# First projection weight block in two transfers, with half-groups first and more unused products at the start

## The chip, the cores and the metric

The kernel runs on one core of a Trainium2 chip. The metric is the device time of one execution in microseconds (us). The program of before was timed three times: 1450.96, 1452.91 and 1454.89 us, with a median of 1452.91. One further execution was profiled; its own time is 1458.39 us and its span, from the first to the last instruction, is 1456.7 us.

The engines are named as in the profile: PE is TensorE (PEld its weight loads), DVE is VectorE, ACT is ScalarE, POOL is GpSimd and SP is SyncE, which here issues most of the transfers. A name with a q (SPq, ACTq) is that engine's sequencer, which issues transfers and waits.

## The reference

One inference step of a decoder trunk with two layers, for a prompt of 256 tokens and for 8 samples of 4 new tokens each (288 rows of 1024 float32 numbers in all). Layer 0 mixes tokens by two kinds of sparse attention that share one input projection; layer 1 by a gated short convolution. A mixture of 32 experts, two for each token, follows each mixer, with a layer norm behind each part. The change touches only the beginning of layer 0:

```python
qa, ka, va, qb, kb, vb, qi, ki, wi = jnp.split(x @ w_in, ATTN_SPLITS, axis=-1)   # w_in: 1024 x 2888
...
y = jnp.concatenate([ya, yb], axis=-1) @ w_out
...
xp = layer_norm(alpha * xp + hp, ln_g[layer, 0], ln_b[layer, 0])
...
xp = layer_norm(alpha * xp + hier_moe(xp, *moe_w), ln_g[layer, 1], ln_b[layer, 1])
```

## The kernel before

Each engine has its own program, written out in order; engines wait for each other through counting semaphores. The start of the program is this.

SyncE issues, in order: the first constants (with the identity matrix for transposes), x of the prompt, x of the samples, and then the input projection's weights in seven column blocks (`W_BLOCKS`), with the second constants between the first block and the second. Block 0 holds the 512 columns of the indexer's queries (`qi`), block 1 has 72 columns, the others 512 or 256. A block lies in memory as 8 chunks of 128 rows of the 1024, so that a chunk is one step of the contraction. Three buffers (`WIN`) take the blocks in turn: block 3 goes to the buffer of block 0, once the four groups of block 0 are done (`proj_psum`).

VectorE clears a tile (`ACC`) at the very start. TensorE multiplies this tile with itself four times into a bank that nobody reads (`idle_products`, line 1300, called at line 1309): unused products of 128x512, while x is still under way. Then it waits for the constants and for x, and transposes x (`transpose_x`, line 1278) in three steps of tokens and two halves of the columns. There are two banks for the halves, and each half-step waits until ScalarE has evacuated the one before the last (`xT_evac`, line 656). After the sixth evacuation TensorE begins with the projection.

`project_in(g)` computes one of 27 groups (`PROJ`): it waits for the weight block where a new one begins, and for the evacuation of an older group from its bank (`proj_evac`), and then accumulates 8 matmuls, one for each chunk, in one bank. For groups 0 to 3 these are 128x288 (line 1331). Behind group 0 stands one matmul for the table of position biases (`bias_table`, line 1283). ScalarE copies it, sends it to memory (`store_table`) and from there GpSimd loads it back in shifted form; group 3 waits for that copy (`tab_sb`). From group 8 on the indexer's score matmuls (line 1350) stand between the groups.

After the projection come attention for the prompt, cache keys and values for the samples, the output projection, the norm, and then for each layer 32 experts, whose weights (three transfers of 2 MB each) go through three buffers. Before the conv layer TensorE waits for the conv state (`ld_state`), which ScalarE's queue has loaded in two transfers.

Of the kernel before, what the change touches and what calls it, by code (L numbers as in the profile page):

```python
# [28 lines left out]
DC = D // 128  # L29
# [35 lines left out]
PROJ = ([(0, 128 * c, 128, QI + c, None, None) for c in range(4)]  # L65
        + [(1, 0, 64, KI, None, None)] + [(1, 64, 8, None, t, 640) for t in range(3)]
        + [(2, 128 * c, 128, QA + c, None, None) for c in range(4)]
        + [(3, 128 * c, 128, KA + c, None, None) for c in range(4)]
        + [(4, 0, 512, None, t, 0) for t in range(3)]
        + [(5, 128 * c, 128, QB + c, None, None) for c in range(4)]  # L70
        + [(6, 0, 128, KB, None, None)] + [(6, 128, 128, None, t, 512) for t in range(3)])
# [38 lines left out]
def build(nc, t):  # L110
    with ExitStack() as ctx:
        build_in(nc, t, ctx)


def build_in(nc, t, ctx):
    def sem(name):
        return ctx.enter_context(nc.semaphore(name))
# [53 lines left out]
    WIN = [att(DC, 512) for _ in range(3)]  # L171
# [46 lines left out]
    SCW = X[NS:NS + 19, 2, :]  # L218
    LNR = [X[64 + 32 * p:65 + 32 * p, 2, :] for p in range(2)]

    bank = [ctx.enter_context(nc.psum_tensor(f"bank{i}", [128, 512], F32)) for i in range(8)]
# [16 lines left out]

    ld_const, ld_x, ld_small, ld_rb, ld_ln, ld_pt, ld_wout = (sem("ld_" + n) for n in ("const", "x", "small", "rb", "ln", "pt", "wout"))
    ld_win = [sem(f"ld_win{k}") for k in range(3)]  # L240
    st_rows, st_out, st_tab, ld_bias, ld_state = (sem(n) for n in ("st_rows", "st_out", "st_tab", "ld_bias", "ld_state"))
    dve_own = sem("dve_own")
    rb_zero, rb_set, tab_psum, tab_sb = (sem(n) for n in ("rb_zero", "rb_set", "tab_psum", "tab_sb"))
    xT_psum, xT_evac, proj_psum, proj_evac = (sem(n) for n in ("xT_psum", "xT_evac", "proj_psum", "proj_evac"))
# [39 lines left out]
    def wait(eng, s, value):  # L284

        if isinstance(value, int) and value <= 0:
            return
        eng.wait_ge(s, value)
# [39 lines left out]
    def proj_bank(g):  # L328
        return 4 + g % 4 if g < P_MOBA else 6 + g % 2
# [22 lines left out]
    def _(sp):  # L352
        w_in = t["w_attn_in"][0].rearrange("(c p) n -> p c n", p=128)
# [3 lines left out]
        for k, (lo, n) in enumerate(W_BLOCKS):  # L357
            if k >= 3:
                sp.wait_ge(proj_psum, PROJ_END[k - 3])
            sp.dma_start(WIN[k % 3][:, :, 0:n], w_in[:, :, lo:lo + n]).then_inc(ld_win[k % 3], 16)  # L360
            if k == 0:
                sp.dma_start(AC, t["consts"][:, C_STAY:C_END]).then_inc(ld_rb, 16)
        sp.dma_start(WOUT, t["w_attn_out"][0].rearrange("(c p) n -> p c n", p=128)).then_inc(ld_wout, 16)
# [133 lines left out]
        for j, i in enumerate(STEPS):  # L497
            lo, n = TILES[i]
# [154 lines left out]
    def _(act):  # L653
# [149 lines left out]
        def experts(layer):  # L803
# [33 lines left out]
            for i, (_, n) in enumerate(TILES):  # L837
                nc.scalar.activation(X[0:n, i, :], X[0:n, i, :], ACT.Copy, scale=ALPHA).then_inc(x_alpha, 1)
# [31 lines left out]
        def row_stats(layer):  # L870

            for j, i in enumerate(STEPS):
                n, m = TILES[i][1], 3 * (3 * layer + j)
                x, junk, col = X[0:n, i, :], YG[0:n, 2 * j, :], slice(i, i + 1)
                act.wait_ge(y_used, 6 * layer + 2 * j + 2)
                nc.scalar.activation(junk, x, ACT.Identity, accum_out=LSUM[0:n, col]).then_inc(ln_part, 1)
                act.wait_ge(ln_part, m + 1)
                nc.scalar.activation(LMEAN[0:n, col], LSUM[0:n, col], ACT.Copy, scale=-1.0 / D).then_inc(ln_part, 1)
                act.wait_ge(ln_part, m + 2)
                nc.scalar.activation(junk, x, ACT.Square, bias=LMEAN[0:n, col], accum_out=LSQ[0:n, col]).then_inc(ln_part, 1)  # L880
                act.wait_ge(ln_part, m + 3)
                nc.scalar.activation(VE[0:n, col], LSQ[0:n, col], ACT.Copy, scale=1.0 / D, bias=EPS).then_inc(ln_stat, 1)  # L882
# [1 line left out]
        route(0)  # L884
        experts(0)

        act.dma_start(SCW[0:16, :], t["state_conv"].rearrange("l b w d -> (l b w) d")).then_inc(ld_state, 16)
        act.dma_start(SCW[16:19, :], t["conv_w"][0]).then_inc(ld_state, 16)
        row_stats(0)
        act.wait_ge(cv_in_T, 1)  # L890
        copy(SCT, bank[7][:, 0:DC * 19].rearrange("p (c n) -> p c n", c=DC)).then_inc(cv_in, 1)
# [1 line left out]
        for j in range(DC):  # L893
            k = j % 2
# [378 lines left out]
    def _(pe):  # L1273
        mm = nc.tensor.matmul

        def tr(out, in_, n):

            return nc.tensor.transpose(out, in_, ID[0:n, 0:n] if n is not None else ID[CAP:2 * CAP, CAP:2 * CAP])  # L1278


        def bias_table():
            pe.wait_ge(ld_rb, 32)
            mm(bank[7][0:17, 0:TABLE_W], RB[0:33, :], OH[0:33, :], start=True, stop=True).then_inc(tab_psum, 1)
# [12 lines left out]
        def idle_products(out, n):  # L1296

            acc = ACC.rearrange("p a n -> p (a n)")
            for _ in range(n):
                mm(out[:, :], acc[:, 0:128], acc, start=True, stop=True)  # L1300
# [5 lines left out]
                mm(out[:, :], ID, x[:, 0:512], start=True, stop=True)  # L1306

        pe.wait_ge(rb_set, 1)
        idle_products(bank[0], 4)
        pe.wait_ge(ld_const, 16)  # L1310
        pe.wait_ge(ld_x, 32)
        transpose_x(0)

        pe.wait_ge(xT_evac, 6)
        def project_in(g):
            load, lo, n, chunk, tile, _ = PROJ[g]
            if g == 0 or PROJ[g - 1][0] != load:
                pe.wait_ge(ld_win[load % 3], 16 * (load // 3 + 1))
            wait(pe, proj_evac, g - 3 if g < P_MOBA else g - 1)
            w = WIN[load % 3][:, :, lo:lo + n]  # L1320
            out = bank[proj_bank(g)]
            for c in range(DC):
                if (tile, n) == (2, 512):
                    for r in range(4):
                        last = mm(out[NS * r:NS * r + NS, 0:n // 4], XT[:, c, SEQ:NTOK], w[:, c, n // 4 * r:n // 4 * (r + 1)],
                                  start=c == 0, stop=c == DC - 1)
                elif chunk is None:
                    tok, rows = TILES[tile]
                    last = mm(out[0:rows, 0:n], XT[:, c, tok:tok + rows], w[:, c, :], start=c == 0, stop=c == DC - 1)
                else:  # L1330
                    last = mm(out[0:n, 0:NTOK], w[:, c, :], XT[:, c, :], start=c == 0, stop=c == DC - 1)  # L1331
            last.then_inc(proj_psum, 1)

        def keys_to_tokens(g):
            (lo, n), part = TILES[g // 2], g % 2
# [10 lines left out]
        def index_scores(i):  # L1346
            qt, h = i // HI, i % HI
            p, n = 64 * (h % 2), 128 * (qt + 1)
            wait(pe, idx_relu, i - 3)
            mm(bank[i % 4][:, 0:n], QKVT[p:p + 64, QI + h // 2, 128 * qt:128 * qt + 128], QKVT[p:p + 64, KI, 0:n],  # L1350
               start=True, stop=True).then_inc(idx_psum, 1)
# [20 lines left out]
        def values(u):  # L1372
            h, qt = u // 2, u % 2
            pe.wait_ge(att_Tevac, u + 1)
            if u % 4 == 0:
                wait(pe, att_Oevac, u // 4 - 1 if u <= 2 * HA else u // 4)
            col = 64 * h if h < HA else 512 + 64 * ((h - HA) // (HB // KVB))
            out = bank[o_bank(u)][64 * (h % 2):64 * (h % 2) + 64, 128 * qt:128 * qt + 128]
            for kt in range(qt + 1):
                last = mm(out, V[:, kt, col:col + 64], PTB[:, u % 2, kt, :], start=kt == 0, stop=kt == qt)  # L1380
            last.then_inc(att_O, 1)

        def unit(u):
# [5 lines left out]
            if u >= 1:  # L1389
                if u - 1 == 2 * HA:  # L1390
                    pe.wait_ge(proj_evac, P_END)
                values(u - 1)

        for g in range(P_MOBA):
            if g == 3:
                pe.wait_ge(tab_sb, 1)
            project_in(g)
            if g == 0:
                bias_table()
            if g == P_IDX:  # L1400
                pe.wait_ge(proj_evac, P_KI)
            if P_IDX <= g < P_IDX + HI:
                index_scores(2 * (g - P_IDX))
                index_scores(2 * (g - P_IDX) + 1)
        pe.wait_ge(idx_relu, 2 * HI)
        for g in range(2):
            last = mm(bank[3][:, 8 * g:8 * g + 8], REP[0:NS, 128 * g:128 * g + 128], V[0:NS, 2, 640:648], start=True, stop=True)
# [4 lines left out]
        for k in range(P_END - P_MOBA):  # L1412
            project_in(P_MOBA + k)
            if k == 0:
                pe.wait_ge(proj_evac, P_VA)
                pe.wait_ge(w_mat, 2)
            unit(2 * k)
            unit(2 * k + 1)
# [83 lines left out]
        for g in range(2):  # L1502
            last = mm(bank[7][0:NS, 0:NK_S], WM[:, g, :], RIS[g], start=g == 0, stop=g == 1)
# [212 lines left out]
        pe.wait_ge(ld_wout, 16)  # L1716
        mix_and_route(0, YT, WOUT)
        experts(0)
        pe.wait_ge(ld_state, 32)
        for c in range(DC):  # L1720
            last = nc.tensor.transpose(bank[7][:, 19 * c:19 * c + 19], SCW[:, 128 * c:128 * c + 128], ID[NS:NS + 19, NS:NS + 19])
        last.then_inc(cv_in_T, 1)
# [6 lines left out]
        for j in range(DC):  # L1729
# [4 lines left out]
            for part in range(3):  # L1734
                w = WC[3 * half + part]
                for c in range(DC):
                    last = mm(bank[3 * (j % 2) + part][:, 0:NTOK], w[:, c, 128 * (j % 4):128 * (j % 4) + 128], XT[:, c, :],  # L1737
                              start=c == 0, stop=c == DC - 1)
# [3 lines left out]
        for c in range(DC):  # L1742
            last = tr(bank[6 + c // 4][0:18, 128 * (c % 4):128 * (c % 4) + 128], UL[:, c, :], 128)
# [35 lines left out]
```

## Time and profile before

| | |
|---|---|
| timed runs | 1450.96, 1452.91, 1454.89 us |
| profiled execution: time, span | 1458.39 us, 1456.7 us |
| mean granted TensorE clock | 0.936 |
| PE busy | 1287.9 us (88%) |
| DVE, ACT, POOL busy | 327.6, 258.3, 120.7 us |
| read and written | 474.85 MB, 22.52 MB: 341 GB/s over the span |

A busy share tells how long an engine had work, and not whether anyone waited for it. The chain of waits does: it begins at the last instruction and goes back, step by step, to what released it. The timeline lists instructions of one kind that follow each other as one row. A matmul of float32 numbers appears as two records, each with a weight load of its own; so 16 records are 8 matmuls. Ends of matmuls are modelled, so that the start of one record and of the next tell its length better than its duration does. The views of stretches print the granted share of TensorE's clock: 1.00 is 2.4 GHz and 0.50 is 1.2 GHz.

### The profile page before, as it was taken

How to read it: one execution, taken by the hardware profiler on the slowest of the kernel's cores; microseconds unless marked ns; L12 is line 12 of the kernel's file. 1: busy time of each engine (PE TensorE's matmuls, PEld its weight loads, DVE VectorE, ACT ScalarE, POOL GpSimd, SP SyncE). 2: the span in 40 equal slices, each digit the busy share in tenths (PEclk: the TensorE clock that was granted, in tenths of full speed). 3: DMA queues.
4: the chain of work that ended last, by engine and by line, in shares of the span. 5: the costliest groups of instructions: out<-in, count | busy, mean ns of one | idle time of the engine just before them, and what ended most of it. 6: DMA issues, size and time to landing. Idle time of an engine off the chain costs nothing.

```text
span 1456.7 us, 14981 instructions
## 1 busy us (share of the span) xinstructions
PE 1287.9 (88%) x5832; PEld 581.2 (40%) x5832; DVE 327.6 (22%) x1087; ACT 258.3 (18%) x569; POOL 120.7 (8%) x168
## 2 busy tenths in 40 slices
PE   8999989899888898988967998989988899899882
PEld 5756545433333333333325774433333333233220
DVE  0052545412111111111004224421111111111004
ACT  1123521211111111111113001021211111111113
POOL 2201210100000001000000000001000100000001
PEclk9999999899999999999988998999999999999996
DMA  7951548599999999999979224549999999999982
GB/s 209 233 190 32 156 145 341 232 394 418 421 420 420 421 420 419 421 420 420 418 269 387 88 101 190 192 186 421 418 423 420 420 422 419 421 420 421 419 336 101
DMA packets 94941, 474.30 MB, mean 326 GB/s; under 512 B 16147, under 2 KB 21827, under 8 KB 78484
## 3 DMA queue, kind: packets, MB, share of 16 engines
q1 hardware_dynamic: 82700, 456.65, 77.9%
q0 software_dynamic: 11104, 13.80, 3.7%
q10 hardware_dynamic: 1064, 2.86, 0.7%
q8 instruction: 48, 0.79, 0.2%
q14 instruction: 25, 0.20, 0.0%
HBM read 474.85 MB, written 22.52 MB: 341 GB/s over the span
## 4 chain that ended last, share of the span: by engine, by line
PE 45%; DMA 38%; SPq 8%; DVE 5%; ACT 1%; issue 1%; POOL 0%; POOLq 0%; ACTq 0%; DVEq 0%
DMA mem<-w_exp_up 35%; PE bank L1615 9%; PE bank L1612 7%; SPq L411 7%; PE bank L1737 7%; PE bank L1331 5%; PE bank L1627 4%; PE bank L1493 4%; PE bank L1278 3%; ACT mem L656 1%; PE bank L1306 1%; DVE mem L1228 1%; PE bank L1563 1%; DMA mem<-w_attn_in 1%; PE bank L1362 1%
## 5 line engine op out<-in xcount | busy, mean ns | idle before, releaser
L1615 PE MATMUL bank<-mem 128*64 128x512 f32 x1024 | 494.4, 639 | 87.6 <-DMA mem<-w_exp_up 87.6
L1612 PE MATMUL bank<-mem 128*64 128x512 f32 x1024 | 504.2, 642 | 3.0 <-ACT mem L656 3.0
L1615 PEld LDWEIGHTS bank<-mem 128*64 128x64 f32 x1024 | 144.9, 147 | 348.6 <-issue 219.0
L656 ACT COPY mem<-bank 64x512 f32<-64x512 f32 (+7 forms) x351 | 168.9, 503 | 543.8 <-PE bank L1627 194.5
L1627 PE MATMUL bank<-mem 128*64 128x512 f32 x1024 | 240.3, 601 | 2.1 <-DVE mem L1200 2.1
L1195 DVE TENSOR_TENSOR mem<-mem,bank 64x512 f32<-64x512 f32 x64 | 44.2, 691 | 608.4 <-ACT mem L659 608.4
L1612 PEld LDWEIGHTS bank<-mem 128*64 128x64 f32 x1024 | 141.1, 147 | 74.0 <-issue 65.1
L659 ACT ACTIVATE mem<-bank 64x512 f32<-64x512 f32 x64 | 37.7, 589 | 585.0 <-PE bank L1615 585.0
L1278 PE MATMUL bank<-mem 128*128 128x128 f32 (+4 forms) x790 | 108.4, 268 | 20.6 <-ACT mem L656 4.7
L1278 PEld LDWEIGHTS bank<-mem 128*128 128x128 f32 (+4 forms) x790 | 80.3, 156 | 114.7 <-issue 97.9
L1627 PEld LDWEIGHTS bank<-mem 128*64 128x64 f32 x1024 | 70.3, 137 | 120.9 <-issue 114.5
L1737 PE MATMUL bank<-mem 128*128 128x288 f32 x384 | 94.8, 411 | 0.7 <-ACT mem L656 0.7
L595 POOL DMA_INDIRECT mem<-x_rows,mem x32 | 32.6, 1018 | 700.1 <-DVE mem L1146 673.2
L1737 PEld LDWEIGHTS bank<-mem 128*128 128x128 f32 x384 | 73.8, 193 | 21.5 <-ACT mem L656 1.0
L1331 PE MATMUL bank<-mem 128*128 128x288 f32 (+1 forms) x288 | 78.8, 431 | 1.9 <-DMA mem<-w_attn_in 1.9
L1200 DVE COPY mem<-bank 128x256 f32<-128x256 f32 x64 | 27.2, 425 | 199.4 <-PE bank L1278 199.2
L1331 PEld LDWEIGHTS bank<-mem 128*128 128x128 f32 (+1 forms) x288 | 55.6, 198 | 21.6 <-issue 4.2
L1493 PE MATMUL bank<-mem 128*128 128x512 f32 x128 | 60.7, 630 | 0.6 <-ACT mem L656 0.6
L602 POOL DMA_INDIRECT y_rows<-mem x32 | 32.2, 1005 | 228.9 <-ACT mem L656 228.9
L1306 PE MATMUL bank<-mem 128*128 128x512 f32 x64 | 40.1, 780 | 4.2 <-ACT mem L882 4.2
L1635 PEld LDWEIGHTS bank<-mem 128*128 128x128 f32 (+1 forms) x192 | 26.6, 191 | 28.7 <-issue 26.4
L1493 PEld LDWEIGHTS bank<-mem 128*128 128x128 f32 x128 | 25.4, 204 | 30.3 <-issue 29.3
(190 smaller groups left out, 637.5 us busy)
## 6 DMA issues: line engine op xcount, KB each, us to landing
mem<-w_exp_gate SPq DMA_DIRECT2D x64, 2048.0 KB, 32.4
mem<-w_exp_up SPq DMA_DIRECT2D x64, 2048.0 KB, 31.4
mem<-w_exp_down SPq DMA_DIRECT2D x64, 2048.0 KB, 35.3
mem<-w_conv_in SPq DMA_DIRECT2D x6, 2048.0 KB, 19.1
mem<-w_attn_in SPq DMA_DIRECT2D x5, 2048.0 KB, 17.1
mem<-w_attn_out SPq DMA_DIRECT2D x1, 4096.0 KB, 16.4
mem<-cache_k_a SPq DMA_DIRECT2D x16, 256.0 KB, 2.6
mem<-y_rows SPq DMA_DIRECT2D x8, 512.0 KB, 5.9
```

The costliest lines, as they stand in the source:

```text
L411: sp.dma_start(WG[k], t["w_exp_gate"][layer, e].rearrange("(p c) f -> p c f", c=DC)).then_inc(ld_wg[k], 16)
L656: return nc.scalar.copy(out, in_)
L659: return nc.scalar.activation(out, in_, ACT.Silu)
L1195: V_.tensor_tensor(h, h, bank[2 + k][CAP:2 * CAP, :], ALU.mult).then_inc(h_done, 1)
L1278: return nc.tensor.transpose(out, in_, ID[0:n, 0:n] if n is not None else ID[CAP:2 * CAP, CAP:2 * CAP])
L1306: mm(out[:, :], ID, x[:, 0:512], start=True, stop=True)
L1331: last = mm(out[0:n, 0:NTOK], w[:, c, :], XT[:, c, :], start=c == 0, stop=c == DC - 1)
L1493: last = mm(bank[2 * i + half][0:n, :], rows, w[:, c, 512 * half:512 * half + 512], start=c == 0, stop=c == DC - 1)
L1612: mm(out[0:CAP, :], x[:, c, :], wg[:, c, :], start=c == 0, stop=c == DC - 1)
L1615: last = mm(out[CAP:2 * CAP, :], x[:, c, :], wu[:, c, :], start=c == 0, stop=c == DC - 1)
L1627: last = mm(out[CAP * half:CAP * half + CAP, :], h[:, f, :], wd[:, f, 512 * half:512 * half + 512], start=f == 0, stop=f == FC - 1)
L1737: last = mm(bank[3 * (j % 2) + part][:, 0:NTOK], w[:, c, 128 * (j % 4):128 * (j % 4) + 128], XT[:, c, :], start=c == 0, stop=c == DC - 1)
```

## The change

The first weight block is loaded in two transfers of four chunks each. The first half has a semaphore of its own, which the conv state's two transfers use again much later (`ld_win0_state`), so that the wait there is for 48. TensorE issues nine unused products before it waits for x and one more after the last evacuation of the transposed x. Then it takes chunks 0 to 3 of group 0 and of group 1, which wait for the first half alone, and then chunks 4 to 7 of group 0, the bias table, and chunks 4 to 7 of group 1. The other groups are as before.

```diff
-            sp.dma_start(WIN[k % 3][:, :, 0:n], w_in[:, :, lo:lo + n]).then_inc(ld_win[k % 3], 16)
+            for cs in (slice(0, DC // 2), slice(DC // 2, DC)) if k == 0 else (slice(0, DC),):
+                sp.dma_start(WIN[k % 3][:, cs, 0:n], w_in[:, cs, lo:lo + n]).then_inc(ld_win0_state if cs.stop < DC else ld_win[k % 3], 16)
...
-        act.dma_start(SCW[0:16, :], t["state_conv"].rearrange("l b w d -> (l b w) d")).then_inc(ld_state, 16)
-        act.dma_start(SCW[16:19, :], t["conv_w"][0]).then_inc(ld_state, 16)
+        act.dma_start(SCW[0:16, :], t["state_conv"].rearrange("l b w d -> (l b w) d")).then_inc(ld_win0_state, 16)
+        act.dma_start(SCW[16:19, :], t["conv_w"][0]).then_inc(ld_win0_state, 16)
...
-        idle_products(bank[0], 4)
+        idle_products(bank[0], 9)
...
-        def project_in(g):
+        def project_in(g, chunks=range(DC)):
             load, lo, n, chunk, tile, _ = PROJ[g]
-            if g == 0 or PROJ[g - 1][0] != load:
+            if load == 0:
+                pe.wait_ge(*((ld_win[0], 16) if DC - 1 in chunks else (ld_win0_state, 16)))
+            elif PROJ[g - 1][0] != load:
                 pe.wait_ge(ld_win[load % 3], 16 * (load // 3 + 1))
...
-            for c in range(DC):
+            for c in chunks:
...
-            last.then_inc(proj_psum, 1)
+            if DC - 1 in chunks:
+                last.then_inc(proj_psum, 1)
...
+        idle_products(bank[0], 1)
+        for g in range(2):
+            project_in(g, range(0, DC // 2))
         for g in range(P_MOBA):
             if g == 3:
                 pe.wait_ge(tab_sb, 1)
-            project_in(g)
+            project_in(g, range(DC // 2, DC) if g < 2 else range(DC))
...
-        pe.wait_ge(ld_state, 32)
+        pe.wait_ge(ld_win0_state, 48)
```

In the order of TensorE's instructions the first place is the start. Before, with the products (128x512) and the first transposes:

```order
L1272 UNCONDITIONAL_BRANCH [waits barrier_Pool_Activation_PE_DVE_SP_release]
L1300 MATMUL bank<-mem 128x512 [waits rb_set]
L1300 MATMUL bank<-mem 128x512 x3
L1278 MATMUL bank<-mem 128x128 [waits ld_x,ld_const]
L1278 MATMUL bank<-mem 128x128 x7
```

On the same engine, in the same place, after the change (all lines are one further down):

```order
L1273 UNCONDITIONAL_BRANCH [waits barrier_Pool_Activation_PE_DVE_SP_release]
L1301 MATMUL bank<-mem 128x512 [waits rb_set]
L1301 MATMUL bank<-mem 128x512 x8
L1279 MATMUL bank<-mem 128x128 [waits ld_x,ld_const]
L1279 MATMUL bank<-mem 128x128 x7
```

Five products have come in ahead of the instruction that waits for x. The second place on TensorE is the end of the transposes and the first groups. Before, the wait for the last evacuation stands at the first matmul of group 0 (L1331), together with that for the weights:

```order
L1278 MATMUL bank<-mem 128x128 [waits xT_evac]
L1278 MATMUL bank<-mem 128x128 x3
L1331 MATMUL bank<-mem 128x288 [waits ld_win0,xT_evac]
L1331 MATMUL bank<-mem 128x288 x7
L1283 MATMUL bank<-mem 17x388 [waits ld_rb]
L1331 MATMUL bank<-mem 128x288 x16
```

On TensorE in the same place after the change, where L1334 is the matmul of the groups and L1284 that of the bias table:

```order
L1279 MATMUL bank<-mem 128x128 [waits xT_evac]
L1279 MATMUL bank<-mem 128x128 x3
L1301 MATMUL bank<-mem 128x512 [waits xT_evac]
L1334 MATMUL bank<-mem 128x288 [waits ld_win0_state]
L1334 MATMUL bank<-mem 128x288 x3
L1334 MATMUL bank<-mem 128x288 [waits ld_win0_state]
L1334 MATMUL bank<-mem 128x288 x3
L1334 MATMUL bank<-mem 128x288 [waits ld_win0]
L1334 MATMUL bank<-mem 128x288 x3
L1284 MATMUL bank<-mem 17x388 [waits ld_rb]
L1334 MATMUL bank<-mem 128x288 [waits ld_win0]
```

One product now has the wait for the last evacuation, four matmuls of each of two groups follow with the wait for the first half, and the bias table stands behind 12 matmuls of the projection instead of 8. The third place is SyncE's start. Before:

```order
L354 DMA mem<-consts 128x512
L355 DMA mem<-x_prompt 128x2x1024
L356 DMA mem<-x_sample 32x1024
L360 DMA mem<-w_attn_in 128x8x512
L362 DMA mem<-consts 128x780
L360 DMA mem<-w_attn_in 128x8x72
```

On SyncE after the change:

```order
L354 DMA mem<-consts 128x512
L355 DMA mem<-x_prompt 128x2x1024
L356 DMA mem<-x_sample 32x1024
L361 DMA mem<-w_attn_in 128x4x512 x2
L363 DMA mem<-consts 128x780
L361 DMA mem<-w_attn_in 128x8x72
```

The transfers ahead of the block are where they were; the ones behind it are one issue later.

## Rows read from the trace of the kernel before

**Rows 1.** The page: chain that ended last, shares of the span by engine.

```profile
PE 45%; DMA 38%; SPq 8%; DVE 5%; ACT 1%; issue 1%; POOL 0%; POOLq 0%; ACTq 0%; DVEq 0%
```

**Rows 2.** Chain of waits, 180 to 420 us: start, length (us), what.

```profile
192.59 0.78 SPq L342
199.47 6.37 DMA mem<-cache_v_b
...
370.80 7.93 SPq L411
378.77 31.87 DMA mem<-w_exp_up
```

**Rows 3.** Chain of waits, 0 to 60 us.

```profile
2.32 11.69 DMA mem<-w_attn_in
14.01 0.14 issue
14.14 6.92 PE bank L1331 x16
21.07 0.75 PE bank L1283 x2
21.82 15.86 PE bank L1331 x64
37.68 5.45 PE bank L1329 x48
43.13 6.07 PE bank L1331 x16
...
49.63 4.08 PE bank L1331 x16
```

**Rows 4.** Timeline of PE, start: start, length, instructions, idle before and its releaser.

```profile
1.61 5.95 PE L1300 MATMUL bank<-mem 128*128 128x512 f32 x8 [1.61 <-DVE mem L911]
8.99 1.06 PE L1278 MATMUL bank<-mem 128*128 128x128 f32 x8 [1.43 <-DMA mem<-x_sample]
10.29 1.94 PE L1278 MATMUL bank<-mem 32*128 32x32 f32 x16 [0.24 <-ACT mem L656]
```

**Rows 5.** Timeline of ACT: the last evacuations of the transposed x.

```profile
11.83 1.07 ACT L656 COPY mem<-bank 128x512 f32<-128x512 f32 x2 [0.32 <-PE bank L1278]
```

**Rows 6.** Stretches: length, busy time (records) of PE, PEld, DVE, ACT, POOL, clock, DMA share, GB/s.

```profile
2.00:6.00 4.00, 4.00 (x5) 1.45 (x5) 0.00 (x0) 1.28 (x1) 0.07 (x1) 1.00 0.99 331
9.00:13.00 4.00, 2.93 (x24) 2.30 (x24) 0.00 (x0) 2.68 (x6) 0.00 (x0) 1.00 1.04 386
13.00:14.10 1.10, 0.00 (x0) 0.00 (x0) 0.00 (x0) 0.00 (x0) 0.00 (x0) 0.50 1.25 313
14.10:19.80 5.70, 5.66 (x12) 4.11 (x13) 0.00 (x0) 0.00 (x0) 0.00 (x0) 0.50 1.01 360
21.70:25.90 4.20, 4.20 (x18) 3.31 (x18) 0.00 (x0) 0.47 (x1) 0.00 (x0) 1.00 0.57 65
40.30:43.00 2.70, 2.70 (x26) 2.67 (x25) 0.00 (x0) 0.17 (x1) 2.70 (x5) 0.50 1.06 117
43.00:47.10 4.10, 4.10 (x12) 2.94 (x11) 0.00 (x0) 0.15 (x1) 2.26 (x4) 0.50 1.04 130
```

**Rows 7.** Timeline of PEld: weight loads of products (L1300), of full-speed 512-column matmuls (L1329).

```profile
4.33 0.34 PEld L1300 LDWEIGHTS bank<-mem 128*128 128x128 f32 x1 [0.52 <-issue]
5.18 0.34 PEld L1300 LDWEIGHTS bank<-mem 128*128 128x128 f32 x1 [0.52 <-issue]
6.04 0.26 PEld L1300 LDWEIGHTS bank<-mem 128*128 128x128 f32 x1 [0.52 <-issue]
6.54 0.19 PEld L1300 LDWEIGHTS bank<-mem 128*128 128x128 f32 x1 [0.24 <-issue]
...
82.43 0.19 PEld L1329 LDWEIGHTS bank<-mem 128*128 128x128 f32 x1 [0.24 <-issue]
82.86 0.19 PEld L1329 LDWEIGHTS bank<-mem 128*128 128x128 f32 x1 [0.24 <-issue]
```

**Rows 8.** Transfers issued before 4 us: name, queue, count, size, us to landing.

```profile
mem<-w_attn_in SPq DMA_DIRECT2D x1, 2048.0 KB, 11.7
...
mem<-consts SPq DMA_DIRECT2D x1, 390.0 KB, 12.3
```

**Rows 9.** Timeline of SP's queue at the start.

```profile
1.81 0.47 SPq L356 DMA_DIRECT2D mem<-x_sample  x1
2.32 0.42 SPq L360 DMA_DIRECT2D mem<-w_attn_in  x1
2.79 0.87 SPq L362 DMA_DIRECT2D mem<-consts  x1
```

More of the change, by code:

```diff
@@ L240, in build_in @@
     ld_win = [sem(f"ld_win{k}") for k in range(3)]
-    st_rows, st_out, st_tab, ld_bias, ld_state = (sem(n) for n in ("st_rows", "st_out", "st_tab", "ld_bias", "ld_state"))
+    st_rows, st_out, st_tab, ld_bias, ld_win0_state = (sem(n) for n in ("st_rows", "st_out", "st_tab", "ld_bias", "ld_win0_state"))
     dve_own = sem("dve_own")
```

## The prediction

> **What bounds the kernel now.** I read the page's shares first, then the chain of waits from its beginning, then the order of time of TensorE's first 26 us, its weight loads alone, the landings of the first transfers, and the clock by stretches. The page says that the chain that ended last is TensorE for 45% and transfers for 38% [rows 1]. Late in the program it is expert weights: transfers of 2 MB follow each other and TensorE waits [rows 2]. The change is not there. At the front the reader should see that the chain goes through the first weight block: it is under way for 11.69 us, lands at 14.01, and from 14.14 on the chain is TensorE without a pause until 49.63 and beyond [rows 3]. So whatever moves the end of the first two projection groups moves all that follows.
>
> Three things set that end. TensorE has finished its four unused products by 7.56 and waits until 8.99 for x [rows 4]. The transposes and their evacuations then run until 11.83 + 1.07 = 12.90 [rows 5]. The weights come 1.1 us after that, at 14.01 [rows 3]. And the first group is slow: its eight matmuls (16 records, since each matmul of these numbers is recorded as two) take 6.92 us, where the same eight take 4.08 at 49.63 [rows 3]. The clock by stretches says why: granted in full until 13.0, 0.50 (1.2 of 2.4 GHz) from 13.0 to 19.8, in full after it [rows 6]. Before it fell, TensorE had done transposes alone since 8.99 and nothing after 10.29 + 1.94 = 12.2 [rows 4]. The slow clock thus costs 6.92 - 4.08 = 2.84 us.
>
> **The products.** The change issues nine before x instead of four. What does one cost? The weight loads show it: one record starts 0.85 us after the other (4.33, 5.18, 6.04), then 0.50 (6.54) [rows 7]. Later, with matmuls of 512 columns at full clock, the step is 0.43 (82.43, 82.86) [rows 7]. So the first products run at half speed, though the clock column prints 1.00 there [rows 6], and only from about 6.1 on at full speed. The eighth record starts at 6.54 + 0.43 = 6.97 and leaves the engine at 7.40. Five more products are ten records of 0.43, 4.3 us: TensorE comes to the transposes at 11.7. x was there at 8.99 at the latest [rows 4]. The transposes begin 11.7 - 8.99 = 2.7 us later. That is the main price of the change, and nothing covers it: TensorE runs in order, ScalarE's evacuations wait for it, and the projection waits for both.
>
> **Transposes, evacuation, the tenth product.** These cost what they cost now, 12.90 - 8.99 = 3.91 us, so the last evacuation ends at 15.6. The additional product stands behind the wait for that evacuation, as the order shows, so it too is on the path: about 0.13 from a release to the first matmul (14.01 to 14.14, [rows 3]) and 2 x 0.43 = 0.86. The first projection matmul starts at 15.6 + 0.13 + 0.86 = 16.6 instead of 14.14, 2.45 us later.
>
> **The two transfers.** The whole block lands at 14.01 today [rows 3, 8]. TensorE now asks for its first half at 16.6 and for the second after eight matmuls, at 20.7. Both have landed by then, so the split and the reordering of the chunks save nothing by themselves; they would if TensorE were ready before 14.0. What they cost is one more issue on SyncE, 0.42 to 0.47 us [rows 9], which pushes back the second constants and the blocks behind them. The constants were under way for 12.3 us from 2.79 on and are wanted by the bias table only at 21.07 today [rows 3, 8, 9]. That table now comes after 12 matmuls instead of 8, at about 22.7; its copy and its stores are ScalarE's, and the group that waits for it is two groups on. I cost all of this at nothing; uncovered it would be that half microsecond. A chunk costs the same in two pieces as in one: the accumulation goes on in its own bank, and the eight matmuls of a group need no more weight loads than before. The late wait for the conv state only counts 16 higher, by a transfer landed at the very start: nothing.
>
> **The clock.** This is the term that the trace of before doesn't show. Today the first group loses 2.84 us. In the new program the stretch without a product or projection is shorter: from 11.7 to 15.7, then 0.86 of product, against 7.56 to 14.14 today (6.6 us), in which the fall came at 13.0. If the full clock holds, two groups are 2 x 4.08 and the table 0.75 [rows 3], so they end at 16.6 + 8.16 + 0.75 = 25.5. Today they end at 21.82 plus a quarter of 15.86, 25.8. Sum: -0.3 us. If the clock falls, the loss lies between nothing and half of a fall as long as today's, (19.8 - 13.0)/2 = 3.4 us; the sum is then -0.3 to +3.1. Nearest is today's row; since the new stretch is shorter by more than a third and a product follows it, I take no fall, with little confidence.
>
> The Trainium skill has a rule that speaks against the change here: on its page "TensorE: Matmul & The Clock Gate", in "Part 4: PE-mode transpose", it says that transposes don't count as TensorE being busy in the way that matmuls do. The fall at 13.0, right after the transposes, agrees. By that rule the clock falls around 16, and the sum would be the second rival's below, not -0.3.
>
> **A later fall.** The groups of 8 columns (37.68, 5.45 us) are followed by 0.50 from 40.3 to 47.1, and the group at 43.13 takes 6.07 instead of 4.08 [rows 3, 6]. It moves by a few tenths with the work before it; it can go (-2.0) or grow by as much (+2.0). I take zero.
>
> **The sum** against the profiled execution (1456.7 us of span, 1458.39 with what lies around it): +2.45 for the late start, -2.84 for the clock, rounded as above to -0.3 at the end of the second group. That execution lies 5.5 us over the median of the three timed runs (1452.91), so I carry the difference, not its level: 1452.6 us. It passes to the end in full, since the cache loads, expert loads and SyncE's waits later in the chain are all released by work that has moved along [rows 2].
>
> **Rivals.**
> 1. *The clock holds* (the forecast): 1452.6, chance 0.50.
> 2. *The clock falls in the new place.* The transposes with the evacuation gap stand between the products and the projection as they do now, and one product of 0.86 us is little against 4.0 us. For it: the row of the fall at 13.0; against it: the shorter stretch. A fall half as long as today's costs 1.7 us, one as long 3.4: +1.4 to +3.1, 1454.3 to 1456.0, middle near 1454.5. Chance 0.34. By this the change gives nothing or costs a little.
> 3. *TensorE is ready when x lands, and the split pays.* This needs products at full speed from the start: 18 x 0.43 = 7.7 us from 1.6, ended at 9.4. Then the transposes start only 0.4 late, the projection at 9.4 + 3.91 + 1.0 = 14.3 at full clock, and ends at 23.2: -2.6 us, 1450.3; with the later fall gone too -4.6, 1448.3. Against it: the half-speed steps up to 6.04 [rows 7] are of the same products in the same place, with nothing changed before them. Chance 0.08.
> 4. *Slower for good: the products stay at half speed.* One mechanism, at the front: the rise of the clock near 6.1 comes later. Each microsecond later makes the products end half a microsecond later; never rising within them, nine take 18 x 0.85 = 15.3 and end at 17.0, 5.3 us beyond 11.7: +5.0, 1457.9. It is over 0.3% (4.4 us) only if the rise comes some 9 us later than in the row. Against it is that row. Chance 0.04.
>
> The rest, 0.04, I leave to what no row tells: another pattern of clock falls in the expert layers, either way.
>
> **How the numbers follow.** This kernel's runs can tell 0.3%, 4.4 us, from no change. Cases 1 and 2 (0.84) lie within it entirely, and most of case 3 and half of the rest too: 0.91. Faster by more than that is case 3 with the later fall gone, and a part of the rest: 0.04. Slower is case 4 and a part of case 2 with a late rise: 0.05. The three runs of before spread by 2 us on each side of their median; with that on the low side and case 2 on the high side the range is 1449.6 to 1456.9.
>
> **What would show it.** In the profile of the changed kernel: weight loads of the products until about 11.3 and the first transpose at 11.7 rather than at 9.0 (the main step); TensorE no longer idle for x or for weights, so no wait for the weight block in front of the first projection matmul, which starts at 16.6 behind a lone product; both halves landed by about 14.5; a granted clock of 1.00 from 6 to 26 if the clock holds, 0.50 beginning between 15 and 19 if it is rival 2; the copy of the second group at about 25.6 where it is now at 25.9. A first transpose at about 9.5 would make the main step wrong. The prediction as a whole would be wrong with a time outside of the band, which would need a difference in the expert layers larger than anything that the front can give.

## The result and the profile after

The changed kernel takes 1460.83 us (median of 21 runs, 1456.37 to 1470.49), the kernel before 1452.86 in the same comparison (21 runs, 1449.93 to 1460.91). The ratio is 1.0048, with a 95% interval of 1.0032 to 1.0064: 7 to 8 us slower, where I had forecast no change at 1452.6. The profiled execution of the changed kernel took 1464.27 us, with a span of 1462.6 us and a mean granted clock of 0.936.

The shares of the chain that ended last, from the page of the changed kernel, answer to [rows 1]:

```profile
PE 45%; DMA 39%; SPq 7%; DVE 5%; ACT 2%; issue 1%; POOL 0%; POOLq 0%; ACTq 0%; DVEq 0%
```

One point more of transfers says little. The chain of waits of the changed kernel from 0 to 70 us (start, length, what) is where the change is to be seen; it answers to [rows 3]:

```profile
1.61 10.99 PE bank L1301 x18
12.60 0.45 PE bank L1279 x4
...
16.37 1.13 PE bank L1301 x2
17.50 5.82 PE bank L1334 x24
23.32 0.75 PE bank L1284 x2
24.07 9.91 PE bank L1334 x40
33.98 0.02 issue
34.00 31.04 DMA mem<-w_attn_in
65.05 0.04 issue
65.09 5.11 PE bank L1334 x13
```

Before, the chain ran on TensorE without a pause from 14.14 on. Now it leaves TensorE at 33.98, the end of group 3, and goes through a weight transfer of 31.04 us: block 3, which is loaded into the buffer of block 0 as soon as group 3 is done. TensorE's order of time in the changed kernel (start, length, records, idle time before and its releaser) has the start, for [rows 4], and the place where that transfer is awaited:

```profile
1.61 10.99 PE L1301 MATMUL bank<-mem 128*128 128x512 f32 x18 [1.61 <-DVE mem L912]
12.43 1.04 PE L1279 MATMUL bank<-mem 128*128 128x128 f32 x8
...
16.37 1.13 PE L1301 MATMUL bank<-mem 128*128 128x512 f32 x2 [0.73 <-ACT mem L657]
17.34 5.98 PE L1334 MATMUL bank<-mem 128*128 128x288 f32 x24
23.25 0.82 PE L1284 MATMUL bank<-mem 33*17 33x388 f32 x2
...
37.92 4.56 PE L1332 MATMUL bank<-mem 128*128 128x8 f32 x48
42.42 5.52 PE L1334 MATMUL bank<-mem 128*128 128x288 f32 x16
47.86 0.49 PE L1354 MATMUL bank<-mem 64*128 64x128 f32 x4
...
61.36 0.49 PE L1354 MATMUL bank<-mem 64*128 64x128 f32 x4
65.09 3.16 PE L1334 MATMUL bank<-mem 128*128 128x288 f32 x7 [3.23 <-DMA mem<-w_attn_in]
```

The first transpose comes at 12.43, the projection at 17.34, the bias table at 23.25. At 61.85 TensorE has nothing left and waits 3.23 us for block 3. The stretches of the changed kernel (length, busy time of the five engines, granted clock, transfers' share, GB/s) answer to [rows 6]:

```profile
8.00:12.40 4.40, 4.40 (x11) 1.85 (x10) 0.00 (x0) 0.00 (x0) 0.00 (x0) 1.00 1.05 390
12.40:16.30 3.90, 2.95 (x25) 2.28 (x23) 0.00 (x0) 2.66 (x6) 0.00 (x0) 1.00 1.10 344
17.00:26.00 9.00, 9.00 (x36) 6.21 (x35) 0.00 (x0) 0.87 (x2) 0.00 (x0) 1.00 0.33 110
...
60.00:64.00 4.00, 1.85 (x10) 1.06 (x9) 0.70 (x2) 0.84 (x3) 0.00 (x0) 1.00 1.08 225
66.00:70.00 4.00, 4.00 (x11) 2.84 (x10) 0.00 (x0) 0.00 (x0) 0.00 (x0) 0.61 1.05 388
```

The clock holds through the transposes and the first groups (1.00). It is lowered behind the wait for block 3 (0.61 from 66 to 70): the group there takes 5.83 us instead of 4.15, which adds 1.7 us to the wait. What made block 3 late is on GpSimd's timeline in the changed kernel: 31.17 is where its loads of the bias table begin, released by the table's arrival in memory.

```profile
31.17 4.89 POOL L527 DMA_DIRECT2D mem<-bias_table  x8 [29.10 <-DMA bias_table<-mem]
```

The transfers that the changed kernel issues from 30 to 36 us (name, queue, count, size, us to landing):

```profile
mem<-bias_table POOLq DMA_DIRECT2D x8, 272.0 KB, 11.5
mem<-w_attn_in SPq DMA_DIRECT2D x1, 2048.0 KB, 31.0
```

Which queue moved packets in the meantime is told by the queues of the changed kernel (packets, MB, their time as a share of 16 engines' time), first from 34 to 40 us, where only one queue is listed, then from 46 to 52:

```profile
q0 software_dynamic: 250, 0.69, 104.8%
...
q0 software_dynamic: 184, 0.52, 56.9%
q1 hardware_dynamic: 188, 0.39, 47.3%
```

The software queue is GpSimd's, the hardware queue q1 SyncE's. For the first six microseconds after its issue no packet of block 3 moves at all (the first come after 42); all 16 engines are at work on GpSimd's loads. From 46 to 52 both share the engines about equally. The kernel before has the same three places, here on GpSimd's timeline, among the transfers issued from 33 to 36 us, and in TensorE's order of time:

```profile
28.54 4.91 POOL L526 DMA_DIRECT2D mem<-bias_table  x8 [26.46 <-DMA bias_table<-mem]
...
mem<-w_attn_in SPq DMA_DIRECT2D x1, 2048.0 KB, 29.3
...
63.06 4.15 PE L1331 MATMUL bank<-mem 128*128 128x288 f32 x16
```

The table's matmul came at 23.25 instead of 21.00, GpSimd's loads at 31.17 instead of 28.54, and block 3, issued at 34.00 instead of 33.69, landed at 65.05 instead of 62.97. Before, it landed 0.09 us ahead of its first use at 63.06. So it lands 2.1 us later, and TensorE asks for it 1.2 us sooner (61.85), in spite of its later start, since the trace of before had a slow first group and a longer fall of the clock from 40 us on. Together these are the wait.

The halves of block 0 landed 10.1 us after their issue (median of the two), some 4 us before the projection began, so neither was waited for, as the changed kernel's transfers from 0 to 4 us show for [rows 8]:

```profile
mem<-w_attn_in SPq DMA_DIRECT2D x2, 1024.0 KB, 10.1
...
mem<-consts SPq DMA_DIRECT2D x1, 390.0 KB, 10.5
```

### The profile page after: what moved, and what is told of

It is laid out like the page before. It is cut to its first block, busy times and chain, and to the rows that moved or that the text cites. A ratio compares the mean times of both kernels' runs of the same rounds, so it can differ in the third digit from the quotient of the medians.

```text
span 1462.6 us, 15006 instructions
## 1 busy us (share of the span) xinstructions
PE 1296.2 (89%) x5844; PEld 583.3 (40%) x5844; DVE 327.6 (22%) x1087; ACT 258.4 (18%) x569; POOL 120.4 (8%) x168
## 4 chain that ended last, share of the span: by engine, by line
PE 45%; DMA 39%; SPq 7%; DVE 5%; ACT 2%; issue 1%; POOL 0%; POOLq 0%; ACTq 0%; DVEq 0%
DMA mem<-w_exp_up 35%; PE bank L1622 9%; PE bank L1619 8%; SPq L412 7%; PE bank L1744 6%; PE bank L1500 4%; PE bank L1634 4%; PE bank L1334 4%; PE bank L1279 3%; DMA mem<-w_attn_in 2%; ACT mem L657 1%; PE bank L1307 1%; DVE mem L1229 1%; PE bank L1301 1%; PE bank L1570 1%
## 5 line engine op out<-in xcount | busy, mean ns | idle before, releaser
L1334 PE MATMUL bank<-mem 128*128 128x288 f32 (+1 forms) x288 | 77.0, 424 | 3.2 <-DMA mem<-w_attn_in 3.2
L1500 PE MATMUL bank<-mem 128*128 128x512 f32 x128 | 65.5, 670 | 0.6 <-ACT mem L657 0.6
L1334 PEld LDWEIGHTS bank<-mem 128*128 128x128 f32 (+1 forms) x288 | 54.6, 194 | 22.6 <-DMA mem<-w_attn_in 3.4
L1307 PE MATMUL bank<-mem 128*128 128x512 f32 x64 | 40.3, 785 | 3.7 <-ACT mem L883 3.7
```

The source lines that it names most:

```text
L1500: last = mm(bank[2 * i + half][0:n, :], rows, w[:, c, 512 * half:512 * half + 512], start=c == 0, stop=c == DC - 1)
```

## The experiments

Two theories stood after the result, and a third came up on the way. The table theory (T for short): the table's matmul now comes later, GpSimd's bias loads with it, they slow block 3, and TensorE waits for it. The late-start theory: ten products make the projection begin later, which passes to the end by itself. The later-falls theory (C): the trace of the changed kernel has two long falls of the clock between 214 and 248 us, where that of before has one short one (214 to 218), and those are the loss. Each ratio is to the kernel before, on the same chip.

**Hold the bias loads back.** GpSimd waits for block 3 before its loads.

```diff
 pool.wait_ge(ld_win[2], 16)
+pool.wait_ge(ld_win[0], 32)
```

> The changed kernel, with GpSimd's loads of the bias table held back until weight block 3 has landed. Theory T (the change pushed the bias table back by 2.25 us, so that GpSimd's loads of it fall on the reload of block 3, which lands at 65.05 us instead of 62.97 while TensorE now wants it about 1.3 us sooner): block 3 lands before 50 us, no pause of TensorE near 62 us, no fall of the clock at 65.7; 5 us less than the changed kernel, about 1455.8 or, where the early part's own gain of 1.3 us shows too, 1451.6. Rival P (the later start of the first projection is the price by itself): stays 0.4 to 0.5% above before, near 1460. Rival C (the difference is made after 200 us, by another pattern of clock falls): stays at or above 1457.

1457.19 us (12 runs), 1.0014 (0.9992 to 1.0035). On GpSimd's timeline of this kernel the loads begin at 41.99, released by block 3:

```profile
41.99 3.20 POOL L528 DMA_DIRECT2D mem<-bias_table  x5 [39.92 <-DMA mem<-w_attn_in]
```

Its transfer took 7.4 us (33.91 to 41.34) instead of 31.04, and the chain of waits stays on TensorE where it left it before (the group after the score matmul starts at once):

```profile
57.25 4.08 PE bank L1335 x16
61.32 0.42 PE bank L1355 x4
61.74 4.08 PE bank L1335 x16
```

That the bias loads make block 3 late is shown, and so is the wait: without them it is gone.

**Table first.** Table and its store ahead of the half-groups, the rest as changed.

```diff
+bias_table()
 for g in range(2):
     project_in(g, range(0, DC // 2))
...
-            if g == 0:
-                bias_table()
```

> The changed kernel, with the bias table's matmul and its copy ahead of the first projection groups instead of behind 12 of their matmuls. Theory T: the table's matmul comes at about 16.6 us instead of 23.25, GpSimd's loads start some 6 us sooner, block 3 lands at 58 to 61 us and TensorE doesn't wait for it; about 1452, the same as before or a little under. Rival P: the first projection starts still 0.75 us later, 1461. Rival C: 1457 or more.

1459.05 us (12 runs), 1.0035 (1.0019 to 1.0051). Table at 17.02, bias loads from 24.62, block 3 landed at 57.46, no wait at 58.49. So the wait went, but the time hardly did. This speaks against the table as the only cause. It doesn't show the late start either: the first matmul of the samples' values starts at 204.26 in this trace, and at 203.34 to 205.88 in the three of before. What its trace has behind that place is the two falls between 211 and 250 us.

**The products alone**, in the kernel before (nine, and one behind the transposes).

```diff
-idle_products(bank[0], 4)
+idle_products(bank[0], 9)
...
+idle_products(bank[0], 1)
```

> The kernel before with the products alone changed: nine before x and one after the last evacuation, the weight block in one transfer, group 0 whole and the table behind it. Theory T: the table comes after 8 matmuls at about 16.6 + 4.1 = 20.7 us, as in the kernel before (21.0), block 3 lands near 62.7; TensorE waits for it by 1 us at most: 1452 to 1454, within 0.1% of before. Rival P: as slow as the changed kernel, 1460. Rival C: 1457 or more.

1457.09 us (12 runs), 1.0022 (1.0005 to 1.0039). The projection starts at 16.70; the table at 20.68 and block 3 at 62.44 are as early as before, and there is no wait. About 3 us with no wait for block 3: the late start seems to cost something by itself, though the interval reaches almost to nothing.

**The split alone**: the changed kernel with four products, and none behind the transposes.

```diff
-idle_products(bank[0], 9)
+idle_products(bank[0], 4)
...
-idle_products(bank[0], 1)
```

> The changed kernel with four products again and none after the last evacuation: the split and the half groups alone. The first projection starts at 13.0 us instead of 14.14. Theory T: with the clock fallen as in the kernel before, 12 matmuls end at about 22 us, the table is 1 us later than before and block 3 lands near 64, 2 us after TensorE wants it: 1454 to 1457. If the clock stays up, the table comes at 19.1 and the time is 1450 to 1452. Rival P: no late start, so 1450 to 1452 in any case.

1455.67 us (12 runs), 1.0016 (0.9994 to 1.0037): not told from before. Its chain of waits shows both sides:

```profile
11.73 6.09 PE bank L1334 x24
...
18.57 9.91 PE bank L1334 x40
28.48 0.02 issue
28.50 31.46 DMA mem<-w_attn_in
```

The half-groups begin at 11.73, where the starts with the whole block come at 12.88 to 14.14, but then TensorE is so far ahead that it waits 3.55 us for block 3, which takes 31.46 again.

**The table late, in the kernel before.** Table and store behind group 1 instead of group 0, beside one more execution of the kernel before.

```diff
-            if g == 0:
+            if g == 1:
                 bias_table()
```

> The kernel before, unchanged, for a second trace. Theory T (the bias table's time, and not TensorE's own, sets when weight block 3 lands: 41.8 to 42.2 us behind the table's matmul in four traces of four different kernels): block 3 lands 42 us behind the table here too. In the first trace x, the weight block and so the first projection were 1.1 us later than in the other kernels' traces; if that was chance, the table comes at 17 to 20 us here instead of 21.00, block 3 at 59 to 62 instead of 62.97, and the whole early part is 1 to 3 us shorter. Rival C (the difference of the two kernels is made after 200 us): the early part as in the first trace.

> The kernel before with only the bias table moved: its matmul behind group 1 instead of behind group 0, and its copy and stores behind group 1's copy. No product, split or chunk is changed. Theory T: the table is 4 us later, block 3 lands 4 us later, TensorE waits for it and the clock falls in that wait: 4 to 6 us slower, ratio 1.003 to 1.004. Rivals P (the later start of the projection is the price) and C: nothing before the table moves, so no difference.

The execution of before took 1454.02 us. The kernel with the late table took 1452.05 us (12 runs), 0.9991 (0.9975 to 1.0008): no loss, and a miss. The table came at 22.55 and GpSimd's loads at 31.49, as meant. But block 3 had been issued at 31.36, ahead of them, and the transfers of this kernel from 30.5 us on show it landed after 22.0 us, at 53.31:

```profile
mem<-bias_table POOLq DMA_DIRECT2D x8, 272.0 KB, 17.3
mem<-w_attn_in SPq DMA_DIRECT2D x1, 2048.0 KB, 22.0
```

Its queues from 31 to 36 us have the block's packets ahead:

```profile
q1 hardware_dynamic: 553, 1.13, 67.8%
q0 software_dynamic: 23, 0.09, 5.3%
```

So it isn't the late table as such: it is which of the two stands first. In every kernel where the bias loads go first and nothing is held, the block lands 32.8 to 34.4 us after the first of them, whenever it was issued. Where the block goes first it is through sooner, and a later table costs nothing.

**The same hold in the kernel before, and in the split alone.**

> The kernel before with GpSimd's loads of the bias table held back until block 3 has landed. Theory T: block 3 lands near 41 us and TensorE never waits for it; where the kernel before is held by it in its ordinary executions, 1 to 3 us faster (0.998 to 0.9993); where, as in the first trace, it lands just in time, no difference. Rivals P and C: no difference.

> Split and half groups with four products and no tenth, as in e4, with GpSimd's loads of the bias table held back until block 3 has landed. In e4 TensorE was 6.4 us ahead of the first trace of before at 43 us and lost 5 of them to the wait for block 3 and the clock's fall behind it. Theory T: it keeps them: 4 to 6 us less than e4, 1450 to 1452, ratio to before 0.996 to 0.999. Rival C: as e4, 1.0016.

1451.96 us, 0.9987 (0.9966 to 1.0008), and 1449.95 us, 0.9986 (0.9963 to 1.0010), 12 runs each. Before gains nothing that can be told, as it hardly waits. The split without products and without the wait has the lowest median of all, 5.7 us under the split with it (on another chip), but that it beats the kernel before is not shown.

**Are the later falls the cause?** The changed kernel again, and with two unused products between projection and experts, which move what follows.

```diff
 project(0, 0, YT, WOUT)
+idle_products(bank[1], 2)
```

> The changed kernel, unchanged, once more, for a second trace and for times beside the next run. Of its first trace 5 to 6 us lie between 205 and 290 us, in two falls of the clock of 6.8 us each that the traces of before (two), e1, e3, e6, e7 and e8 don't have; the first 205 us are 2.3 to 4.9 us longer than in the two traces of before. Theory T (the early part alone is the cause, and the later falls were chance): no such falls in this trace, the early part 207 to 209 us, a time near 1456 in the profile and a median 4 to 5 us above before. Theory T+C (the later early part brings the work of that stage where the clock falls in most executions): the two falls again, and the median 6 to 8 above before.

> The changed kernel with two unused products (2 x 0.86 us) behind the first half of the output projection's first tile, at about 208 us, ahead of the stage in which the clock fell twice. They cost 1.7 us of TensorE and shift what follows by as much. Theory T+C: the two falls are gone, 6.6 us less, so about 5 us faster than e9. Theory T: the falls were chance; 0 to 2 us slower than e9.

1459.89 us (12 runs), 1.0042 (1.0021 to 1.0062), and 1463.69 us (10 runs), 1.0063 (1.0039 to 1.0086). The falls are gone in the trace of the second, and it isn't faster (the added products themselves were expected to cost 1.7). Beside them, a single run each of two earlier kernels:

> e2 once more, for a second trace. There block 3 landed at 57.5 us and TensorE didn't wait for it, but the two falls between 205 and 250 us stood in the trace as in that of the changed kernel, and its median was 1.0035. Theory T+C: the two falls again, the stage from the sample values to the first expert 81 us long. Theory T: 74 to 76 us, as in before.

> The kernel before for a third trace. Both theories: no double fall between 205 and 250 us, the stage from the sample values to the first expert 74 to 76 us long, the early part 203 to 206 us.

1456.62 us, this time without falls, and 1454.23 us. In stretches, first the profiled changed kernel, then a further execution of it (e13, below), then the kernel before:

```profile
211.00:218.00 7.00, 7.00 (x49) 4.28 (x46) 3.81 (x14) 1.14 (x4) 0.00 (x0) 0.85 0.01 2
242.00:250.00 8.00, 8.00 (x14) 3.21 (x13) 4.18 (x19) 0.69 (x3) 0.00 (x0) 0.71 1.04 436
```

```profile
211.00:218.00 7.00, 7.00 (x47) 3.62 (x48) 3.81 (x14) 1.14 (x4) 0.00 (x0) 1.00 0.01 2
242.00:250.00 8.00, 7.64 (x41) 3.92 (x40) 4.17 (x26) 1.49 (x6) 0.00 (x0) 1.00 1.04 444
```

```profile
211.00:218.00 7.00, 7.00 (x33) 4.09 (x26) 3.12 (x13) 1.14 (x4) 0.00 (x0) 0.76 0.01 2
```

The same program has the falls in one execution and not in another, 81.13 against 74.45 us from the first sample-value matmul to the first expert matmul (before: 74.5 to 75.8 in three traces), and both executions are slower than before. The theory falls as the main cause; how often the two falls come in either kernel, four traces against three don't tell.

**The prices, all on one chip**: changed, changed and held back, before and held back, products alone and held back.

> The changed kernel again, unaltered. Both theories: 1.004 to 1.005 of the kernel before, as in its earlier runs. It is the point against which the two causes are priced: the first projection starts about 4 us later than in the kernel before, and TensorE waits some 3 us for the fourth weight block at 62 us.

> The changed kernel with GpSimd's bias loads held back until the fourth weight block has landed: late start without the wait. If the wait for the block is the main cause, 1.000 to 1.001 (5 us under the changed kernel). If the late start is the main cause, 1.003 or more. If both add, 1.0015 to 1.0025, 3 to 4 us under the changed kernel.

> The kernel before with the bias loads held back in the same way: neither late start nor wait. If both causes add, 0.998 to 0.9993, and about 4 us under the changed kernel that is held back, which is the price of the late start alone. If the wait is all there is, within 1.5 us of that kernel.

> The kernel before with ten unused products (nine, and one behind the evacuation of x) and the bias loads held back: the late start without the split and without the half groups. If split and half groups do nothing by themselves, within 1.5 us of the changed kernel that is held back. If they cost something, this one is faster by more than that.

| kernel | median (runs) | ratio to before | first projection matmul | last score matmul |
|---|---|---|---|---|
| changed | 1461.92 (9) | 1.0055 (1.0036 to 1.0074) | 16.66 | 82.88 |
| changed, held back | 1457.49 (12) | 1.0032 (1.0012 to 1.0052) | 16.75 | 81.34 |
| before, held back | 1453.91 (12) | 1.0015 (0.9995 to 1.0035) | 13.02 | 80.43 |
| products alone, held back | 1455.04 (12) | 1.0014 (0.9997 to 1.0032) | 17.26 | 80.23 |

The wait for block 3 is worth 1461.92 - 1457.49 = 4.4 us. What the change costs without that wait (late start, split and half-groups together) is 1457.49 - 1453.91 = 3.6 us. Drawing the runs again and again gives 0.2 to 6.8 and 0.6 to 7.9 (95%). Neither is nothing, then, but which of them is larger isn't shown. The late start alone, products held back against before held back, comes to 1455.04 - 1453.91 = 1.1 us, which can't be told from nothing; without the hold the same products came out at 1.0022 (above). The ratios of the two held-back kernels came out higher than expected (1.0032, 1.0015), their distance as expected. Products alone lie 2.4 us under the changed kernel held back (-1.0 to 6.2), more than the 1.5 that I had allowed; whether split and half-groups cost something stays open.

## Why the prediction was wrong, step by step

**The products and the late start: right mechanism, too small against ordinary executions.** First transpose 12.43 for 11.7 (the eighteenth record ended later, since the full clock came later; four products took 5.33 to 6.59 us in the eight traces that have four), first projection matmul 17.34 for 16.6. But I set this against one execution of before, with x at 8.99 and the projection at 14.14. In a second trace of before, TensorE's order of time is:

```profile
8.49 1.06 PE L1278 MATMUL bank<-mem 128*128 128x128 f32 x8 [1.55 <-DMA mem<-x_sample]
...
13.65 4.12 PE L1331 MATMUL bank<-mem 128*128 128x288 f32 x16 [1.92 <-DMA mem<-w_attn_in]
17.70 0.82 PE L1283 MATMUL bank<-mem 33*17 33x388 f32 x2
```

In a third it started at 13.04. Against the three, the start of the changed kernel is 3.2 to 4.3 later, not 2.45.

**The clock that comes back: true of one execution, not of all.** The 2.84 us of the first group, which the prediction gave back in full, are not lost in this second trace: its first group takes 4.12 at full clock, as it does in the trace of e7 (4.12), while in before, e12 and e15 it takes about 6.9. The term is worth 2.84 in some executions and nothing in others. This is why the sum was -0.3 and not a small loss. My forecast of the clock itself was right: it stayed at 1.00 in the changed kernel, through 3.9 us of transposes and evacuations between the products (stretch 12.40 to 16.30). The Trainium skill ("TensorE: Matmul & The Clock Gate", "Part 4: PE-mode transpose") says that transposes don't count as TensorE being busy in the way that matmuls do. The fall around 16 that the prediction took from this rule did not come here (1.00 from 12.40 to 16.30). The clock held at this place in all ten traces of kernels with the ten products, so this was no luck; that the one execution I read had a slow group to give back was.

**The later fall: taken as zero.** Measured against the trace that the sum used, TensorE came to the groups of 8 columns at 37.92 instead of 37.61: +0.3, where the sum had -0.3. The fall behind them was then 1.6 us shorter (47.86 against 49.14), within the 2.0 that I had allowed. So up to there the sum holds, and the changed kernel is ahead. It loses that and more at block 3: its last score matmul comes at 85.31, before at 81.59.

**Split and constants: right.** No wait for either half. The constants landed 10.5 us after their issue, long before the table.

**The table at no cost: the step that failed.** "That table now comes after 12 matmuls instead of 8, at about 22.7; its copy and its stores are ScalarE's, and the group that waits for it is two groups on. I cost all of this at nothing." The table came at 23.25, and neither ScalarE nor group 3 waited. But GpSimd waits for the stored table too, and its loads then share the transfer engines with block 3. I followed the table to the instruction that waits for it on TensorE, and not to the queue that its arrival in memory releases. That block 3 landed 0.09 us ahead of its use stood in the trace of before, at 62.97 and 63.06. I never asked which transfer had no slack. In place of nothing the runs show a wait of 3.2 us (1.6 to 3.2 in the four traces of the changed kernel) and, in three of the four, a slow group that adds 1.7 behind it; with the loads held back the changed kernel takes 4.4 us less (0.2 to 6.8).

**"It passes to the end in full"** held for the early part: the changed kernel reaches its last score matmul at 82.88 to 85.31 in the traces of its four executions (with e10, whose added products come later; mean 84.6), before at 77.49 to 81.59 in three (mean 79.9), changed and held back at 80.21 and 81.34. That is +4.7 us in the traces against 7 to 8 in the medians. The rest, 2 to 3 us, is within the intervals, or partly the two long falls of the clock behind 211 us (in two of its four traces, and in none of three of before, of which one has a single short one). I can't settle which, nor why table first keeps 1.0035 without the wait. What the late start is worth depends on the execution it is set against: with the loads held back in both, the changed kernel is 0.9 us later at the last score matmul in the two traces of the table (81.34 against 80.43, where before had the slow first group), and 3.6 in the medians.

**The rivals.** None of them was this one. Their slower case asked for products that stay at half speed; the loss came from a transfer 45 us later, that the change doesn't touch. The chance of 0.05 for slower had no mechanism behind it but the clock. (The middle of the second rival's 1454.3 to 1456.0 is 1455.2, not the 1454.5 that stands there; nothing in the miss hangs on it.)

## What to carry to other kernels

When an edit moves a producer, follow everything that its result releases, over memory and other engines' queues, until no waiter is left, and list the transfers that land just in time: one with a slack of 0.1 us is as critical as a wait. A number that is to be given back (a slow clock) should be seen in more than one execution before it enters a sum.

## What the runs showed of the hardware

- A load of 2 MB issued by SyncE took 7.4 to 7.9 us with GpSimd's bias loads held back, 22.0 us issued 0.13 us ahead of them, 28.5 to 31.5 us issued 2.8 to 5.2 us after the first of them, and 24 us (table first) issued 9 us after it. In the changed kernel no packet of the load moved for 8 us behind its issue, while GpSimd's queue kept all 16 engines busy; once both moved, they shared the engines about equally. The loads move little for the time they take: 0.69 MB in the 6 us from 34 to 40, 115 GB/s, where 390 GB/s moved from 8 to 12.4 with the engines no busier.
- The granted clock stayed at 1.00 through 3.9 us of transposes with gaps when products stood before and behind them, and also in the split alone, where four products stood before them and the groups behind them began at 11.73. With a further gap for the weights until 12.88 to 14.14 it fell in four of the six traces that start so.
- Executions of one program differ by falls of the clock in different places: 6.7 us between two traces of the changed kernel in one stretch (74.45 and 81.13 us).
